# Attention in runs of four tiles, with the fourth run shared between two query tiles by 0/1 weights

**Profile.** The page is one execution under the profiler, slowest core; times in us unless marked ns, Lnnn a source line. Parts: engine busy times, 40 slices in busy tenths (PEclk is TensorE's granted clock), DMA queues, the critical chain, the costliest instruction groups (busy, mean ns, idle before and its releaser), DMA issues.

```text
span 520.3 us, 8420 instructions; the slowest of 8 cores (518.7 to 520.3 us)
## 1 busy us (share of the span) xinstructions
PE 505.6 (97%) x2543; PEld 407.9 (78%) x2543; DVE 290.7 (56%) x473; ACT 291.0 (56%) x533; POOL 70.2 (14%) x114
## 2 busy tenths in 40 slices
PE   3999999999999999999999999999999999999995
PEld 2898888877787788766777788888888888888884
DVE  3726893545604560426688777836657455467514
ACT  4736553863674385475767576845835638156411
POOL 1011250642015000300024212100000000000001
PEclk9999999999999999999999999999999999999999
DMA  7984868432702230103700304669777776766602
GB/s 204 308 243 108 238 218 236 126 108 57 199 23 100 52 112 20 46 16 76 249 1 1 123 3 102 183 154 309 188 182 186 185 196 180 183 178 196 194 19 81
DMA packets 37157, 72.61 MB, mean 140 GB/s; under 512 B 4213, under 2 KB 6005, under 8 KB 37114
## 3 DMA queue, kind: packets, MB, share of 16 engines
q1 hardware_dynamic: 37114, 72.07, 50.1%
HBM read 71.01 MB, written 1.05 MB: 138 GB/s over the span
## 4 chain that ended last, share of the span: by engine, by line
PE 96%; DMA 1%; ACT 1%; issue 1%; DVEq 0%; SPq 0%; DVE 0%; POOLq 0%; POOL 0%; ACTq 0%
PE ps L1347 25%; PE ps L1349 25%; PE ps L1348 24%; PE ps L1512 5%; PE ps L1538 4%; PE ps L1522 2%; PE ps L1357 2%; PE ps L1363 2%; PE ps L1360 2%; PE ps L1507 1%; DMA xt_raw<-xt 1%; PE ps L1609 1%; PE ps L1470 1%; PE ps L1494 1%; PE ps L1484 1%; PE ps L1414 1%
## 5 line engine op out<-in xcount | busy, mean ns | idle before, releaser
L1145 DVE SCALAR_TENSOR_TENSOR ring_lo<-ring_raw,columns,ring_hi 128x512 fp32r<-128x512 f32 x96 | 66.5, 749 | 17.2 <-ACT ring_hi L769 17.2
L769 ACT ACTIVATE ring_hi<-ring_raw,columns 128x512 fp32r<-128x512 f32 x96 | 62.4, 721 | 14.9 <-DMA ring_raw<-w_gu 14.7
L1347 PE MATMUL ps<-ring_hi,h_hi 128*128 128x512 f32 x176 | 69.0, 392 | 0.0
L1349 PE MATMUL ps<-ring_hi,h_lo 128*128 128x512 f32 x176 | 68.6, 390 | 0.0
L1348 PE MATMUL ps<-ring_lo,h_hi 128*128 128x512 f32 x176 | 68.5, 389 | 0.0
L1347 PE MATMUL ps<-wkv_hi,xt_hi 128*128 128x512 f32 x128 | 51.1, 399 | 0.0
L1349 PE MATMUL ps<-wkv_hi,xt_lo 128*128 128x512 f32 x128 | 49.9, 390 | 0.0
L1348 PE MATMUL ps<-wkv_lo,xt_hi 128*128 128x512 f32 x128 | 49.9, 390 | 0.0
L690 ACT ACTIVATE keys<-turns 32x512 f32<-32x512 f32 x64 | 40.2, 628 | 9.0 <-POOL turns L568 8.2
L1347 PE MATMUL ps<-xt_hi,wkv_hi 128*128 128x512 f32 x96 | 39.4, 410 | 0.0
L1347 PEld LDWEIGHTS ps<-ring_hi,h_hi 128*128 128x128 f32 x176 | 33.1, 188 | 7.2 <-issue 0.4
(11 more groups left out here) (184 smaller groups left out, 978.9 us busy)
## 6 DMA issues: line engine op xcount, KB each, us to landing
ring_raw<-w_gu SPq DMA_DIRECT2D x88, 256.0 KB, 3.9
ring_raw<-w_down SPq DMA_DIRECT2D x44, 256.0 KB, 3.7
xn_sb<-xn SPq DMA_DIRECT2D x17, 512.0 KB, 6.3
xt_raw<-xt SPq DMA_DIRECT2D x32, 256.0 KB, 4.2
ring_raw<-w_out SPq DMA_DIRECT2D x12, 256.0 KB, 7.2
wkv_raw<-w_kd SPq DMA_DIRECT2D x8, 256.0 KB, 7.7
own_raw<-w_dq SPq DMA_DIRECT2D x8, 256.0 KB, 7.9
own_raw<-w_qa SPq DMA_DIRECT2D x8, 256.0 KB, 4.3
```

Source lines behind the costliest of these rows:

```text
L769: act.activation(hi, raw, ACT.Copy, scale=gain).then_inc(tail_hi_done, 1)
L1145: dve.scalar_tensor_tensor(lo, raw, gain, hi.bitcast(F32), ALU.mult, ALU.subtract).then_inc(tail_split, 1)
L1347: pe.matmul(to, a_hi, b_hi, start=first, stop=False)
L1349: return pe.matmul(to, a_lo, b_hi, start=False, stop=last)
```

**Timings so far.**

| what | value |
|---|---|
| time, median of 3 | 522.42 us (521.73 to 522.54) |
| the profiled execution's own time | 522.15 us |
| its span, slowest core | 520.3 us (cores 518.7 to 520.3) |
| PE busy | 505.6 us, 97% |
| DVE busy | 290.7 us, 56% |
| ACT busy | 291.0 us, 56% |
| POOL busy | 70.2 us, 14% |
| PE's share of the chain that ended last | 96% |
| DVE busy, 240 to 310 us | 53.0 of 70 us |
| ACT busy, 240 to 310 us | 46.8 of 70 us |

**Task.**

```python
sc = einsum('bhqd,bhkd->bhqk', qi, kt) * HEAD_DIM ** -0.5      # head_dim 64
sc = where(key_chunk <= query_chunk, sc, NEG)                   # chunks of 64 tokens
p = softmax(sc, axis=-1)                                        # two maps per head
a = p[:, :, 0] - lam * p[:, :, 1]
o = rms_norm(a @ v, subln_g) * (1.0 - lambda_init)              # v_dim 128
x = x + rms_norm(concat(swa_out, o) @ w_out, norm_mix_post)
x = x + rms_norm((silu(h @ w_gate) * (h @ w_up)) @ w_down, norm_ffn_post)   # h = rms_norm(x)
```

**Change tried.** The 16 key tiles are now four runs of four tiles. Query tile b always needs runs 0, 1 and 2 and a always run 0. The fourth, the spare run, belongs to b on cores 0 to 3 and to a on cores 4 to 7. All cores run one program, so the queries of the spare run are made as `w_a*q_a + w_b*q_b` with weights 0 and 1, and the row minima, sums and outputs of the spare run are assigned by such weights too. A head has 5 units of two runs and 5 turn groups. VectorE writes each unit negated from PSUM to SBUF and accumulates its minimum in the same operation; ScalarE takes the exponential in place in SBUF with scale -1. Score banks are two pairs, turns have two banks, outputs one bank per head in turn. ScalarE copies the sums of a and b out of PSUM unscaled, VectorE adds the spare run's, and the reciprocals of the row sums enter in the square and in GpSimd's scaling. Both outputs of a head go through the norm together. The diff, cut to its core:

```diff
+RUNS = 4
+SPARE = 3
+UNITS_PER_HEAD = 5
+READS_PER_HEAD = 8
+EXPS_PER_HEAD = 6
+GROUPS_PER_HEAD = 5
+PIECES_PER_HEAD = 3
...
+def unit_runs(u):
+    if u == 2:
+        return [(1, 0, 0), (0, 0, 0)]
+    m = 1 if u < 2 else 0
+    return [(m, 0, 1), (m, 1, 1)] if u in (0, 3) else [(m, 2, 1), (m, SPARE, 2)]
+READS = [(0, 0, 2, 1, 0, OF_B), (1, 0, 1, 1, 2, OF_B), (1, 1, 1, 1, SPARE, OF_SPARE), (2, 0, 1, 1, 0, OF_A),
+         (2, 1, 1, 0, 0, OF_A), (3, 0, 2, 0, 0, OF_B), (4, 0, 1, 0, 2, OF_B), (4, 1, 1, 0, SPARE, OF_SPARE)]
...
+EXPS = [(1, OF_B), (1, OF_SPARE), (1, OF_A), (0, OF_A), (0, OF_SPARE), (0, OF_B)]
+GROUP_FIRST = (0, 0, 4, 8, 12)
+GROUP_PIECE = (0, 1, 1, 1, 2)
+GROUP_TO = (1, 0, 0, 0, 2)
...
+    PAIRS = (0, 2, 4)
+    TURN_BANK, O_BANK = 4, 6
...
+            def exp(h, i):
+                m, of = EXPS[i]
+                act.wait_ge(bias_ready, 2 * h + (2, 1)[m])
+                probs = probs_of(h, m, of)
+                act.activation(probs, probs, ACT.Exp, bias=of_map(bias, h, m)[:, of:of + 1], scale=-1.0,
+                               accum_out=of_map(sums, h, m)[:, of:of + 1]).then_inc(exped, 1)
...
+            def o_copy(h):
+                act.wait_ge(attended, GROUPS_PER_HEAD * (h + 1))
+                if h >= 1:
+                    act.wait_ge(o_normed, 2 * h)
+                for s in range(2):
+                    act.activation(o_row[:, s, :], ps[:, o_bank(h), (1 - s) * VD:(2 - s) * VD], ACT.Copy).then_inc(o_step, 1)
+            def o_square(h, s):
+                act.wait_ge(o_read, 2 * h + s + 1)
+                if h >= 1 or s >= 1:
+                    act.wait_ge(o_squared, 2 * h + s)
+                act.activation(o_junk[:, :], o_row[:, s, :], ACT.Square, scale=o_scale_col(h, s),
+                               accum_out=o_ss[:, 2 * h + s:2 * h + s + 1]).then_inc(o_squared, 1)
...
+            def spare_queries():
+                dve.wait_ge(q_copied, 4)
+                dve.wait_ge(swa_turned, 2 * GROUP)
+                dve.tensor_scalar(qs_spare[:, :, :], qs[:, 0, :, :], spare_of_a, None, ALU.mult).then_inc(q_spare_made, 1)
+                dve.wait_ge(q_spare_made, 1)
+                dve.scalar_tensor_tensor(qs_spare[:, :, :], qs[:, 1, :, :], spare_of_b, qs_spare[:, :, :], ALU.mult, ALU.add)\
+                    .then_inc(q_spare_made, 1)
+            def read_scores(h, u):
+                dve.wait_ge(scored, UNITS_PER_HEAD * h + u + 1)
+                b = score_bank(UNITS_PER_HEAD * h + u)
+                for i, (unit, first, banks, m, run, of) in enumerate(READS):
+                    if unit != u:
+                        continue
...
+                    to = probs_of(h, m, OF_A) if of == OF_A else probs_b[h % 2][:, m, run * HT:(run + banks) * HT]
+                    col = of_map(least, h, m)[:, of:of + 1]
+                    start = None
+                    if run == 2:
+                        dve.wait_ge(scores_read, READS_PER_HEAD * h + i)
+                        start = col
+                    dve.tensor_scalar(to.rearrange("p (a n) -> p a n", a=banks), ps[:, b + first:b + first + banks, :], -1.0, start,
+                                      ALU.mult, ALU.min, accum_out=col).then_inc(scores_read, 1)
+            def bias_of(h, m):
+                dve.wait_ge(scores_read, READS_PER_HEAD * h + (8, 4)[m])
+                of = bounds[:, :].rearrange("p (a n) -> p a n", a=3)
+                if h >= 1 or m == 0:
+                    dve.wait_ge(bias_ready, 2 * h + (1, 0)[m])
+                sum_wait(dve.tensor_tensor(of, of_map(least, h, m).unsqueeze(1).broadcast_to([P, 3, 3]),
+                                           strike.rearrange("p (a n) -> p a n", a=3), ALU.add))
+                dve.tensor_reduce(of_map(bias, h, m), of, AX.X, ALU.min).then_inc(bias_ready, 1)
...
+            def factor_of(h):
+                dve.wait_ge(exped, EXPS_PER_HEAD * (h + 1))
+                dve.wait_ge(bias_ready, 2 * (h + 1))
+                of = choice[:, :].rearrange("p (m a n) -> p m a n", m=2, a=3)
+                for m in range(2):
+                    last = dve.tensor_tensor(of[:, m], of_map(sums, h, m).unsqueeze(1).broadcast_to([P, 3, 3]),
+                                             weights.rearrange("p (a n) -> p a n", a=3), ALU.mult)
+                sum_wait(last)
+                sum_wait(dve.tensor_reduce(totals[:, :].rearrange("p (m a) -> p m a", m=2), of, AX.X, ALU.add))
+                inverse = recip[:, 2 * h * 3:2 * (h + 1) * 3]
+                sum_wait(dve.reciprocal(inverse, totals[:, :]))
+                sum_wait(dve.scalar_tensor_tensor(factor[:, 3 * h:3 * h + 3], inverse[:, 3:6], neg_lam[:, 0:1], totals[:, 0:3],
+                                                  ALU.mult, ALU.mult))
...
+            def combine(h, piece):
+                of = (OF_A, OF_B, OF_SPARE)[piece]
+                dve.scalar_tensor_tensor(probs_of(h, 0, of), probs_of(h, 1, of), factor[:, 3 * h + of:3 * h + of + 1],
+                                         probs_of(h, 0, of), ALU.mult, ALU.add).then_inc(combined, 1)
+            def o_read_of(h):
+                dve.wait_ge(o_step, 2 * h + 2)
+                spare = ps[:, o_bank(h), 2 * VD:3 * VD]
+                for s in range(2):
+                    dve.scalar_tensor_tensor(o_row[:, s, :], spare, (spare_of_a, spare_of_b)[s], o_row[:, s, :],
+                                             ALU.mult, ALU.add).then_inc(o_read, 1)
...
+            spare_queries()
             swa_out_of(1)
             part_keys(GROUPS - 1, 0)
             part_keys(GROUPS - 1, 1)
...
+            for u in range(3):
+                read_scores(0, u)
+            bias_of(0, 1)
             mix_lo_of(0)
             mix_lo_of(1)
+            read_scores(0, 3)
+            read_scores(0, 4)
+            bias_of(0, 0)
             dve.wait_ge(lam_step, 5)
+            read_scores(1, 0)
             factor_of(0)
             combine(0, 0)
-            top_of(1, *second[0])
...
-            top_of(1, *second[1])
...
+            for u in range(1, 3):
+                read_scores(1, u)
+            bias_of(1, 1)
+            for h in range(DH):
+                more, most = h + 1 < DH, h + 2 < DH
+                combine(h, 1)
+                combine(h, 2)
+                if h == 0:
+                    read_scores(1, 3)
+                if more:
+                    read_scores(h + 1, 4)
+                    bias_of(h + 1, 0)
+                if h >= 1:
+                    o_read_of(h - 1)
+                if most:
+                    for u in range(3):
+                        read_scores(h + 2, u)
+                    bias_of(h + 2, 1)
+                    read_scores(h + 2, 3)
...
+                if more:
+                    factor_of(h + 1)
+                    combine(h + 1, 0)
...
+            def score(h, u):
+                n = UNITS_PER_HEAD * h + u
+                b = score_bank(n)
+                masked = u not in (0, 3)
+                if n >= 2:
+                    pe.wait_ge(scores_read, reads_through(n - 2))
+                if h == 0 and u in (1, 4):
+                    pe.wait_ge(q_spare_made, 2)
                 if masked:
...
+                    for a, (m, run, s) in enumerate(unit_runs(u)):
...
+                    for a, (m, run, s) in enumerate(unit_runs(u)):
+                        row = key_rows(run, m)
+                        q = qs_spare[row:row + HD, 2 * h + m, :] if s == 2 else qs[row:row + HD, s, 2 * h + m, :]
+                        last = pe.matmul(ps[:, b + a, cols], q, keys[row:row + HD, run, h, cols], start=not masked,
                                          stop=not masked or part == 1)
                 last.then_inc(scored, 1)
...
+            def turn_a(h, g):
+                n = GROUPS_PER_HEAD * h + g
+                pe.wait_ge(combined, PIECES_PER_HEAD * h + GROUP_PIECE[g] + 1)
+                if n >= 2:
+                    pe.wait_ge(a_copied, n - 1)
                 for a in range(4):
...
+                    probs = probs_a[h % 2][:, 0, a * P:(a + 1) * P] if g == 0 else \
+                        probs_b[h % 2][:, 0, (GROUP_FIRST[g] + a) * P:(GROUP_FIRST[g] + a + 1) * P]
+                    last = pe.transpose(ps[:, turn_bank(n), a * P:(a + 1) * P], probs, ident[:, :])
...
-            project_values(last, 0, 0, KC)
+            last = GROUPS - 1
+            project_values(last, 0, 0, KC - 2)
             pe.wait_ge(q_copied, 4)
             pe.wait_ge(k_stored, 4 * last + 2)
             pe.wait_ge(k_parted, 2 * GROUPS)
-            score(0, *first[0])
-            project_values(last, 1, 0, 1)
+            score(0, 0)
+            project_values(last, 0, KC - 2, KC)
             pe.wait_ge(masks_made, 3)
-            score(0, *first[1])
-            project_values(last, 1, 1, 2)
+            score(0, 1)
+            for c in range(3):
+                project_values(last, 1, c, c + 1)
+                score(0, 2 + c)
+            project_values(last, 1, 3, 6)
```

(238 more changed lines are left out.)

201 lines of the change are left out of this document (70 added, 131 removed).

**Effect.** New time over old: 1.0242, so slower.

The changed kernel takes 534.65 us (median of 4 runs, 533.54 to 535.85), the kernel before 522.08 us beside it: a ratio of 1.0242, 95% interval 1.0212 to 1.0273. It is 12.6 us slower; the forecast was 2 us faster.

A forecast was written before the change was run, and what follows sets the result against it. TensorE, busy for 97% of the span, was taken as the bound. Terms of -11.9, +7.2, +1.2, +1.0 and +1.6 us gave -0.9 us, taken as -2 us for overlap: 520.4 us, range 515.5 to 525.5.

The forecast's parts named there:

- The work removed: Four heads: one masked unit, one turn and one attend fewer each, 11.9 us of TensorE work, all on the path.
- The two waits at the head boundaries: Ends of heads 0 and 1: TensorE idles about 3.6 us each for VectorE's copy, factors and first combine, 7.2 us.
- the chain between them: VectorE's factors of head h+1, between copy and combine: five small operations with four waits, estimated at 1.3 us.
- The waits for the wide second combine of head 0 and the reads behind it: Head 0: the second combine, now 1,536 wide, and reads queued behind it cost perhaps 1.2 us more.
- the norm of the last head: At the end: both outputs pass four engine steps before one transpose, behind three output chunks (4.1 us): about 1 us short.
- the residual sum: After the first output projection: 4.2 us to this sum, covered by two chunks (2.8 us) instead of four: 1.6 us.
- some waits would overlap work charged separately: Whole sum: overlap of some waits was the reason to take -2 us instead of the summed -0.9 us.
- The case named as the strongest for the other side: Heads 0 to 2: slower minimum-accumulating copies make VectorE the limit, ending at 525 us; chance of slower 0.26.

**Why the prediction was wrong.**

The prediction was 520.4 us (515.5 to 525.5), faster; measured were 534.65 us, slower by 12.6 us. The main cause: TensorE, which idled for 0.3 us in the changed stretch before, idled for 17.2 us in it after the change, and its clock dropped behind the long waits, which cost 6.3 us more. Together that is 23.5 us against 11.9 us of work removed, a loss of about 11.6 us. The two longest waits, 4.04 and 4.32 us at the ends of heads 0 and 1, come from VectorE's program order: the read of a score unit of head h+2 stands ahead of the factors of head h+1, which TensorE needs first. With the factors and the first combine moved ahead of those reads and nothing else changed, the kernel took 526.86 us, 7.8 us less.

Step by step:

- The work removed (one masked score unit, one turn, one attend in each of four heads, 11.9 us) was right. The masked unit took 1.60 us again (234.68 to 236.28 us in the trace after).
- The two waits at the head boundaries were foreseen, at their place and with their cause: 3.6 us each was forecast, 4.04 and 4.32 us were measured. The read took 1.22 us and the combine 0.75 us; the chain between them took 1.6 and 1.9 us instead of 1.3 us. Part of that is a slip of addition: five operations at 0.224 us and four waits at 0.1 us, the terms the forecast named, make 1.5 us.
- The waits for the wide second combine of head 0 and the reads behind it were put at 1.2 us and measured 0.33 and 0.28 us, half of it.
- At the end, 1.0 us for the norm of the last head and 1.6 us for the residual sum were forecast, 1.19 and 1.75 us measured.
- Two waits were missed, which is the second step that failed. VectorE does four low parts of the output weights ahead of head 3's second combine (1.94 us), and the low part for the seventh chunk stands behind head 2's output (1.62 us). The forecast charged nothing for them. With the low parts moved as well as the factors the kernel took 522.99 us, 3.9 us less than with the factors alone. With two short waits for GpSimd's norms of earlier heads (0.17 and 0.58 us) and three gaps of about 0.2 us, all waits make 16.9 us by the profile, where the sum had 11.0 us.
- The step that failed outright is that a wait was charged at its own length and nothing for the clock behind it. TensorE's clock was at its upper level, 1.00, in all the stretch before the change; behind waits of 4.04, 4.32 and 1.94 us the granted clock averaged 0.66 over windows of 10, 10 and 5 us, that is, part of the time at 1.2 GHz instead of 2.4. With 15 useless products filling each of the first two waits, and nothing else changed, the clock stayed at 1.00 around both waits and the kernel took 529.96 us, 4.7 us less. Timed directly, the work from the end of each of the three waits to the return of the full clock took 5.57, 5.05 and 4.34 us, where the same groups elsewhere in the trace take about 2.95, 2.95 and 2.7 us: 6.3 us in all, 4.7 us of it behind the first two.
- The forecast took 1.1 us off its sum because some waits would overlap work charged separately. That went the wrong way: the waits were longer in sum than charged, not shorter.

The sum with the measured terms is -11.9 + 16.9 + 6.3 = +11.3 us, against 11.4 us in the stretch. It has to come out so, as idle and busy time of one window; what speaks for its parts is that the 6.3 us were found in single groups too and that filling the first two waits gave back 4.7 us, what had been found behind them. Between the spans of the slowest cores 13.4 us were lost, and the 2 us of it outside the stretch stay unexplained. The case named as the strongest for the other side, VectorE as the limit because its copies with a minimum are slow, is not what made the loss: the copy took 1.22 us with 0.08 us for the read-out against 1.218 us for the plain reduction, VectorE was busy for 64.8 of 118.8 us, and the two moves in its order brought the kernel from 534.65 to 522.99 us with its amount of work unchanged. Its amount of work may matter for what is left once the order is mended. With the second combine moved ahead too, the kernel took 522.3 us, no better than the 522.99 us without that, and 0.87, 1.14 and 0.74 us of waits remained in the heads. That limit stays open.

**What to carry to other kernels.**

When TensorE never waited before and gets waits of several microseconds, charge each twice: once for its length, and once for the slower clock that may follow; here 17.2 us of idleness brought 6.3 us of slower work. For every wait at a loop boundary, follow the other engine's program order from what it has just been handed back to what the waiting engine needs next, and put the chain that is needed first ahead of reads that could wait: that move alone was worth 7.8 us. Follow the last rounds of a loop in the same way, since what is dealt out there (weights to be split, outputs to be normed) stands in the same queues.

**What was not expected of the hardware.**

The same wait does not cost the same clock on every core. In the changed kernel the waits of about 4 us were followed by a lower clock on all eight cores, but over 265 to 275 and 285 to 295 us it was 0.66 to 0.74 on five of them and 0.83 on the other three. Shorter waits sometimes cost nothing. In the kernel with the filled waits, TensorE waited 2.04 us for head 3's second combine on core 0 and the granted clock over 300 to 312 us was 1.00; on core 1 it waited 2.00 us for the same combine, and the clock over the same 12 us was 0.86. The cores fall into classes in this way: with the factors, the low parts and the second combine all moved, 14 cores with a mean clock of 0.999 had a median span of 518.0 us and 16 with 0.995 had 520.2 us. One drop thus costs about 2.2 us by this estimate, which fits the 1.6 to 2.6 us read behind single waits. The slowest core of the run of 522.3 us, with a span of 520.5 us, was one of the four at 0.995. "TensorE: Matmul & The Clock Gate" of the Trainium skill, Part 1, says that the window in which activity is judged runs freely and does not start with the kernel. The two cores agree with that, with 1.00 and 0.86 behind waits of nearly the same length; that the window's position is the reason is not shown here.

VectorE's two tiny operations on the sums (128x9) took 0.61 and 0.89 us as a pair at the ends of heads 0 and 1, and 0.25 us at 302.21 us, where GpSimd was busy only for the first 0.1 us. In the first two cases GpSimd was splitting a weight tile:

```profile
262.33 2.49 POOL L604 TENSOR_TENSOR early_lo<-early_raw,early_hi 128x512 fp32r<-128x512 f32 x2 [42.15 <-ACT early_hi L794]
...
283.86 2.48 POOL L604 TENSOR_TENSOR early_lo<-early_raw,early_hi 128x512 fp32r<-128x512 f32 x2 [2.78 <-ACT early_hi L794]
```

The pairs, started at 264.31 and 285.56 us, ended at 264.92 and 286.45 us, 0.1 us after GpSimd's operations (264.82 and 286.34 us). "SBUF — State Buffer" of the Trainium skill, in Who interferes with whom, says that a VectorE instruction with two inputs in SBUF contends with a GpSimd instruction that reads SBUF, and that the shared ports are an exclusive lock; the times agree, with 0.4 to 0.6 us added to the chain on which TensorE waited. With the factors and the first combine moved, the pairs stood clear of the splitting and took 0.24 and 0.25 us on core 1, and another operation with two small inputs (128x9), 0.16 us elsewhere, now began at 278.51 us, 0.5 us into a splitting, and took 0.80 us.
